# A bias table in 128 partitions, and scratch rows written from 32 and 128 of them

**Trace summary.** One profiled execution on the slowest core, in us unless ns is written; L12 is line 12 of the kernel. 1 busy time (PEld: TensorE's weight loads), 2 busy tenths in 40 slices (PEclk: granted clock), 3 DMA queues, 4 the chain that ended last, 5 costly groups with the idle time before them and its releaser, 6 DMA issues. The chain is left out here.

```text
span 486.1 us, 7755 instructions; the slowest of 8 cores (459.2 to 486.1 us)
## 1 busy us (share of the span) xinstructions
PE 381.1 (78%) x3252; PEld 328.0 (67%) x3252; DVE 186.7 (38%) x440; ACT 152.1 (31%) x273; POOL 69.3 (14%) x81
## 2 busy tenths in 40 slices
PE   2289999001686994798789999789877979999996
PEld 1167678001575882586667788688766979899994
DVE  1257667700365561221011533603353364503135
ACT  2255333300431230532103334425636453311110
POOL 0000006000021427045524131000000000000000
PEclk9999999555596998799979999979979989999999
DMA  6998657882358665145533665612063200030153
GB/s 153 310 330 275 182 173 66 36 221 65 121 124 286 197 212 174 43 138 168 174 115 121 206 198 179 218 47 86 5 233 99 98 1 1 1 113 2 34 157 116
DMA packets 23355, 66.59 MB, mean 137 GB/s; under 512 B 5611, under 2 KB 7787, under 8 KB 23287
## 3 DMA queue, kind: packets, MB, share of 16 engines
q1 hardware_dynamic: 15832, 44.43, 28.3%
q0 software_dynamic: 6880, 21.51, 18.2%
q10 hardware_dynamic: 608, 0.15, 0.2%
HBM read 63.35 MB, written 2.72 MB: 136 GB/s over the span
## 5 line engine op out<-in xcount | busy, mean ns | idle before, releaser
L1409 PE MATMUL proj<-yT,raw 128*128 128x136 f32 x512 | 67.7, 291 | 37.4 <-DMA raw<-w_in 36.3
L1409 PEld LDWEIGHTS proj<-yT,raw 128*128 128x128 f32 x512 | 64.5, 199 | 43.0 <-issue 40.8
L1421 PE MATMUL proj<-Wh,hT 128*128 128x256 f32 (+1 forms) x288 | 88.1, 306 | 3.5 <-issue 3.3
L1422 PE MATMUL proj<-Wl,hT 128*128 128x256 f32 (+1 forms) x288 | 83.5, 290 | 3.5 <-issue 3.5
L1423 PE MATMUL proj<-Wh,hT 128*128 128x256 f32 (+1 forms) x288 | 83.6, 290 | 2.7 <-issue 2.6
L1421 PEld LDWEIGHTS proj<-Wh,hT 128*128 128x128 f32 (+1 forms) x288 | 53.3, 185 | 9.1 <-issue 7.7
L1422 PEld LDWEIGHTS proj<-Wl,hT 128*128 128x128 f32 (+1 forms) x288 | 53.5, 186 | 7.6 <-issue 6.6
L1423 PEld LDWEIGHTS proj<-Wh,hT 128*128 128x128 f32 (+1 forms) x288 | 53.1, 185 | 4.4 <-issue 3.4
L1050 DVE TENSOR_TENSOR Wl<-raw,Wh 128x1024 fp32r<-128x1024 f32 x13 | 15.9, 1225 | 65.8 <-ACT Wh L762 65.8
L1430 PE MATMUL proj<-hT,Wh 128*128 128x344 f32 (+2 forms) x112 | 39.6, 354 | 0.0
L1431 PE MATMUL proj<-hT,Wh 128*128 128x344 f32 (+2 forms) x112 | 38.2, 341 | 0.0
(11 more groups left out here) (245 smaller groups left out, 597.8 us busy)
## 6 DMA issues: line engine op xcount, KB each, us to landing
raw<-w_in SPq DMA_DIRECT2D x37, 512.0 KB, 5.1
raw<-w_mod SPq DMA_DIRECT2D x16, 512.0 KB, 9.3
raw<-w_gate SPq DMA_DIRECT2D x8, 512.0 KB, 4.5
region<-x_pre SPq DMA_DIRECT2D x8, 448.0 KB, 14.4
raw<-w_early SPq DMA_DIRECT2D x8, 384.0 KB, 3.9
region<-up_scratch POOLq DMA_DIRECT2D x4, 448.0 KB, 3.9
region<-w_keys SPq DMA_DIRECT2D x8, 192.0 KB, 10.6
raw<-w_late SPq DMA_DIRECT2D x2, 512.0 KB, 4.4
```

Source lines behind the costliest of these rows:

```text
L1409: ins = mm(bank[:, 0:OS], left, x, start=(n == 0), stop=(n == len(tiles) - 1))
L1421: mm(out, hT[:, k, 0, tok], wh, start=(k == 0), stop=False)
L1422: mm(out, hT[:, k, 0, tok], wl, start=False, stop=False)
```

**Timings so far.**

| | before |
|---|---|
| time, median of 3 runs (lowest to highest) | 487.75 us (485.06 to 487.84) |
| profiled execution: its own time | 487.85 us |
| profiled execution: span of its slowest core | 486.1 us |
| spans of the 8 cores | 459.2 to 486.1 us |
| TensorE busy (share of the span) | 381.1 us (78%) |
| VectorE, ScalarE, GpSimd busy | 186.7, 152.1, 69.3 us |
| data moved by DMA | 66.59 MB, mean 137 GB/s |

**Computes.**

```python
def t5_bucket(dist):
    d = jnp.maximum(dist, 0)
    large = MAX_EXACT + (jnp.log(jnp.maximum(d, 1) / MAX_EXACT)
                         / math.log(MAX_DIST / MAX_EXACT) * (N_BUCKETS - MAX_EXACT)).astype(jnp.int32)
    large = jnp.minimum(large, N_BUCKETS - 1)
    return jnp.where(d < MAX_EXACT, d, large)
...
    s = jnp.einsum('bqhcd,bkhcd->bchqk', qb, k) * scale
    bias = jnp.moveaxis(rel_table[t5_bucket(qp[:, None] - k_pos[None, :])], -1, 0)
    causal = qp[:, None] >= k_pos[None, :]
    s = jnp.where(causal, s + bias, -jnp.inf)
    p = jax.nn.softmax(s, axis=-1)
    a = p[:, 0] - lam * p[:, 1]
    return jnp.einsum('bhqk,bkhe->bqhe', a, v)
...
    h = rms_norm(x, norm_w) * (1.0 + scale[:, None]) + shift[:, None]
    proj = (h @ w_in)
    qa, fa, ia, ga, za, qb, kb, vb, zb = jnp.split(proj, splits, axis=-1)
```

**Patch.** The table's values are laid out in 128 partitions: the input `rel` is repeated 32 times along its columns, so that partition p holds the row of head p mod 4, and the product and ScalarE's copy cover 128 partitions. `own_scratch` is laid out with the token outermost and the heads inside, and partition p writes 4 copies of its row (for the tokens p // 4 + 32 r, of head p mod 4); `sample_scratch` has 32 rows with the 4 heads inside, and each of its 4 writes reads a stretch of its own from 32 partitions, one row from each. The loads that read the scratch back follow the new pitch.

```diff
-    sample_d = nc.dram_tensor("sample_scratch", [H, 32 * SPITCH], F32, kind="Internal").ap()
-    own_d = nc.dram_tensor("own_scratch", [H, P, 2 * P], F32, kind="Internal").ap()
+    sample_d = nc.dram_tensor("sample_scratch", [32, H * SPITCH], F32, kind="Internal").ap()
+    own_d = nc.dram_tensor("own_scratch", [P, H, 2 * P], F32, kind="Internal").ap()
...
-    sig_c, lamv, lamp, rel = s0(2 * KT_N), s0(4, DH), s0(2, DH), s0(H)
+    sig_c, lamv, lamp, rel = s0(2 * KT_N), s0(4, DH), s0(2, DH), s0(P)
...
-                        rows, first = bias_s[32 * m:32 * m + 32, gr, :], sample_d.offset + (2 * gr + m // 2) * 32 * SPITCH + QS - 1
+                        rows, first = bias_s[32 * m:32 * m + 32, gr, :], sample_d.offset + (2 * gr + m // 2) * SPITCH + QS - 1
...
-                                     bass.AP(sample_d.tensor, first, [[SPITCH - 1, 32], [2 * PAGE, (TAIL - 32) // 64], [1, 64]])
+                                     bass.AP(sample_d.tensor, first, [[H * SPITCH - 1, 32], [2 * PAGE, (TAIL - 32) // 64], [1, 64]])
...
-        pool.dma_start(own_d, spread(tab[0:H, DMAX - P:DMAX + P], 1, P)).then_inc(tab_out, 16)
+        pool.dma_start(bass.AP(own_d.tensor, own_d.offset, [[2 * P, P], [P * 2 * P, H], [1, 2 * P]]),
+                       spread(tab[:, DMAX - P:DMAX + P], 1, H)).then_inc(tab_out, 16)
         for i in range(4):
 
-            pool.dma_start(bass.AP(sample_d.tensor, sample_d.offset + i * QS * (SPITCH - 1), [[32 * SPITCH, H], [SPITCH, QS], [1, SWIDE]]),
-                          spread(tab[0:H, 64 * i:64 * i + SWIDE], 1, QS)).then_inc(tab_out, 16)
+            pool.dma_start(bass.AP(sample_d.tensor, sample_d.offset + i * QS * (H * SPITCH - 1), [[SPITCH, 32], [1, SWIDE]]),
+                           tab[32 * i:32 * i + 32, 64 * i:64 * i + SWIDE]).then_inc(tab_out, 16)
...
-            pool.dma_start(bias[:, h % 2, PRE:SEQ], bass.AP(own_d.tensor, own_d.offset + h * P * 2 * P + P,
-                                                            [[2 * P - 1, P], [1, P]])).then_inc(bias_in[h % 2], 16)
+            pool.dma_start(bias[:, h % 2, PRE:SEQ], bass.AP(own_d.tensor, own_d.offset + h * 2 * P + P,
+                                                            [[H * 2 * P - 1, P], [1, P]])).then_inc(bias_in[h % 2], 16)
...
-                act_fn(tab[0:H, TABW * n:TABW * n + TABW], proj[0:H, 1, 0:TABW], ACT.Copy).then_inc(s["side_ok"], 1)
+                act_fn(tab[:, TABW * n:TABW * n + TABW], proj[:, 1, 0:TABW], ACT.Copy).then_inc(s["side_ok"], 1)
...
-                ins = mm(proj[0:H, 1, 0:TABW], rel[0:33, :], hot[0:33, TABW * n:TABW * n + TABW], start=True, stop=True)
+                ins = mm(proj[:, 1, 0:TABW], rel[0:33, :], hot[0:33, TABW * n:TABW * n + TABW], start=True, stop=True)
...
-    shared["rel"] = np.concatenate([x["rel_table"], np.full((1, H), NEG, np.float32)])
+    shared["rel"] = np.tile(np.concatenate([x["rel_table"], np.full((1, H), NEG, np.float32)]), (1, P // H))
```

More of the change, by code:

```diff
@@ L571, in _ @@
                     for gr in range(2):
-                        rows, first = bias_s[32 * m:32 * m + 32, gr, :], sample_d.offset + (2 * gr + m // 2) * 32 * SPITCH + QS - 1
+                        rows, first = bias_s[32 * m:32 * m + 32, gr, :], sample_d.offset + (2 * gr + m // 2) * SPITCH + QS - 1
                         sp.dma_start(rows[:, 0:TAIL - 32].rearrange("p (n k) -> p n k", k=64),
-                                     bass.AP(sample_d.tensor, first, [[SPITCH - 1, 32], [2 * PAGE, (TAIL - 32) // 64], [1, 64]])
+                                     bass.AP(sample_d.tensor, first, [[H * SPITCH - 1, 32], [2 * PAGE, (TAIL - 32) // 64], [1, 64]])
                                      ).then_inc(bias_s_in, 16)
                         sp.dma_start(rows[:, TAIL - 32:TAIL],
-                                     bass.AP(sample_d.tensor, first + (TAIL - 32) // 32 * PAGE, [[SPITCH - 1, 32], [1, 32]])
+                                     bass.AP(sample_d.tensor, first + (TAIL - 32) // 32 * PAGE, [[H * SPITCH - 1, 32], [1, 32]])
                                      ).then_inc(bias_s_in, 16)
```

**Outcome.** Run time went down by 6.1%.

The changed kernel takes 456.88 us (median of 10 executions, 453.89 to 468.83) where the kernel before, timed beside it on the same chips, takes 487.46 us (483.79 to 490.93). The ratio is 0.9386, with a 95% interval of 0.9307 to 0.9464: 6% faster, 30.6 us.

What follows compares the result with a forecast made beforehand. DMA was taken to bound the kernel where the change acts: 25 us saved in TensorE's wait for w_in, about 4 from full clock, 2 given back to page gathers, net 27, giving 460 us, range 440 to 468.

Steps and rivals of the forecast that it cites:

- Packets that are slow, not bytes that are many: Between 86 and 100 us the scratch-and-gather queue takes 78.9% of the engines' time for only 0.38 MB; slow packets fill it.
- The hole in which TensorE waits for weights: TensorE's wait for the next w_in blocks, before the change 34.9 us, shrinks to about 10 us: 25 saved.
- all that was queued (4.2 MB): At about 78 us: 1.05 MB scratch, 1.57 gathered pages, about 1.6 w_in; at 244 GB/s 17 us, landing at about 95.
- about 4 us for blocks that TensorE would run sooner at the full clock: After the hole, where the granted clock was 0.50, TensorE runs the next blocks sooner at full clock: about 4 us gained.
- the sum: Net 27 us on the path that sets the end: 25 from the hole, about 4 from the clock, 2 given back.
- 2 us back to the page gathers: The page gathers will meet less idle DMA time, so 2 us of the gain are given back.
- the mechanism: Scratch writes reading 4 partitions hold up the DMA; nearly the same bytes from 128 and 32 partitions let w_in land sooner.
- the other terms: Besides the full clock's 4 us: 25 us saved in TensorE's wait for w_in and 2 us given back to page gathers.
- The rival that the forecast named: Packets are slow for writing or number, not source partitions; 34.9 us remain, time stays 488 us; within 1% had 0.06.

**Why the prediction was right.**

The forecast was 460 us (440 to 468), faster with a chance of 0.92; the time is 456.88 us against 487.46.

The main cause: the kernel before reads 1.07 MB of scratch rows (512.0 and 4 x 132.9 KB of 1,024 bytes) out of the four neighbouring partitions 0 to 3, and those together gave 27 GB/s (0.38 MB in 14 us) while their packets held the DMA engines that the weights need: a block of weights took 38.4 us to land, 5.4 us in the changed kernel. TensorE waited 36.3 us for the next weights; with the rows read from 32 and 128 partitions it waits 9.0. Three runs show that it is the partitions. Four partitions far apart (0, 37, 74, 111), with writes of the old shape, brought the wait to 11.2 us and a profiled execution to 462.0 us (484.67 us is the lowest time of the kernel before beside it). Writes of a single partition each, still out of 0 to 3 but dealt to nearly all engines (91.9% of their time), again moved 0.38 MB in 14 us and left the time where it was (ratio 1.0008, 0.9937 to 1.008). And reads from 0, 33, 66 and 99, in the old shape, lay between, with 22.1 us of waiting and 469.33 us. The Trainium skill, SBUF — State Buffer, says in its section on the DMA port swizzle that partitions 0 to 3 and 32 to 35 sit on one of 16 ports, and gives 27.6 GB/s measured for 0 to 3. By its table 66 and 99 share another port, and 0, 37, 74 and 111 have one each. The 27 GB/s and the order of these runs (36.3, 22.1 and 11.2 us of waiting) agree.

Point by point:

- "Packets that are slow, not bytes that are many" held. A packet of the queue with the scratch writes took 1.9 us between 86 and 100 us; while the writes run in the changed kernel (80 to 90 us) one takes 0.23 us, page gathers included. The number of packets is not the cause: with four partitions far apart the queue counts the 6,880 of before over the whole kernel, and two thirds of the wait are gone.
- The hole in which TensorE waits for weights was forecast to shrink from 34.9 to about 10 us, 25 saved, all that was queued (4.2 MB) moving at 244 GB/s. It shrank to 6.3 us for the longest wait and 9.0 for all, 27.3 saved. The rate was sized a little low: the stretch from 86 to 100 us now runs at 290 GB/s.
- The forecast added about 4 us for blocks that TensorE would run sooner at the full clock, without a row to size it by. That was too much. The products on the block of weights after the longest wait still take 3.97 us at a granted clock of 0.50, where 2.09 is the time at full clock; only those on a later block are faster, 3.59 to 2.09, 1.5 us.
- A wait of 2.6 us of TensorE for ScalarE, which itself waited for the scratch writes, was left out of the sum and is gone as well.
- The forecast gave 2 us back to the page gathers, which would meet less idle DMA time. This loss did not come. From the first value unit on, both kernels take the same time (350.8 us before, 350.5 after), and 119 us of each hold nearly the same work at 169 GB/s.
- The sum was 27 us and the profiles show 31.4 between the scratch writes and the first value unit, 30.5 of which arrive at the end (486.1 to 455.6 us); the profiled kernel reached its first scratch write 1.2 us later. So the mechanism was right, but that the time came out within about 3 us is in part luck: the 2.5 us too many for the full clock cover part of the 6.9 us that the other terms were short (2.3, 2.6 and 2).
- The rival that the forecast named, that the packets are slow for the writing or for their number and the time stays at 488 us, was tried by the writes of a single partition and by the far-apart partitions. The second alone refutes it: the same writes, as many packets, and 459.07 us at the lowest, 462.0 us in the profiled execution. What the forecast did not see is a part of the shape: before the change each write had an outermost dimension of 4, and near the end of the hole only a quarter of the engines' time is taken (0.25 from 110 to 120 us, and 0.25 from 95 to 105 us where the write of own tokens alone reads partitions 0 to 3). The Trainium skill, DMA: Bandwidth & Descriptors, says in its section on why a DMA increments its semaphore by 16 that the slowest dimension sets how many of the 16 engines a transfer gets. By it the old writes get 4, and 4 of 16 is this 0.25. With far-apart partitions and the old shape the scratch writes were through 23.3 us after their issue against 11.9 in the changed kernel (when GpSimd, which waits for them, went on), but TensorE waited only 2.2 us longer. Whether that is the shape or the fewer partitions was not taken apart.

**What to carry to other kernels.**

Here DMAs that repeat a few partitions of SBUF were limited by the partitions that they read, and what they cost was mostly not their own time but that of the transfers beside them on the same engines. Look for a stretch in which the DMA share is high and the GB/s are low: from 86 to 100 us the two queues moved 0.54 MB for 81.6% of the engines' time before, and 4.06 MB for 89.9% after. Where the few partitions feed a single write the share can be low as well (0.25 at 58 GB/s with the write of own tokens alone on them). Where the value is made by a product, making it in 128 partitions can cost next to nothing (here 0.55 us for ScalarE's copy of 128 partitions against 0.54 for 4, and 1.03 us for two products against 0.93), and then each partition can write its own part. If only a few partitions can be had, far-apart ones can do much better than neighbours, but the step matters: 0, 37, 74 and 111 left 11.2 us of waiting, 0, 33, 66 and 99 left 22.1.

**What the runs showed of the hardware.**

- Partitions 0 to 3 together gave 26 to 29 GB/s as the source of DMAs that held most of the engines' time: 0.38, 0.38 and 0.37 MB in 14 us on the profiled cores of the kernel before, the one with single-partition writes and the one with the sample rows alone there; in the last, 0.26 MB in 9 us in which no gather was on the queue. (On some other cores of the kernel before, gathers had begun by then, and the queue moved up to 0.86 MB in the 14 us.)
- Four partitions in steps of 33 were clearly worse than four in steps of 37 (22.1 against 11.2 us of waiting for the weights; 16.9 to 22.1 against 9.7 to 14.4 on the eight cores).
- Half of the slow bytes delays the weights by a good half (20.8 and 21.5 us) whether the writes leave almost no engine time to others (90% taken) or, toward the end, hold a quarter of it.
